# Output projection of tile pairs by Strassen's scheme: seven block products in place of eight

## The chip, the cores and the metric

The kernel runs on the 8 cores of one Trainium2 chip. Each core takes one of the 8 prompt sequences (2048 tokens) and 128 of the 1024 sample tokens, with all weights; no data passes between cores. The metric is the device time in microseconds of the slowest core.

## The reference

A trunk of four layers. Each layer normalises its input, projects it to nine column groups, mixes them in three head groups, and projects the mixed 2048 columns back to 1024, normalises and adds:

```
def trunk_layer(x, ...):
    h = rmsnorm(x, pre_g)
    proj = h @ w_in                                   # 1024 -> 6400 columns
    u, v, z_a, p, z_b, xc, bg, cg, z_c = split(proj)
    a_out = u * (tril(w_s) @ rmsnorm(v, v_g) + b_s)   # chunks of 128 tokens
    b_out = ((window_mean(p) - p) @ w_pg) * pool_scale
    c_out = bg * conv3(cg * xc)                       # causal, width 3
    mix = concat([a_out * silu(z_a), b_out * silu(z_b), c_out * silu(z_c)])   # 2048 columns
    out = mix @ w_out                                 # 2048 -> 1024
    return x + rmsnorm(out, post_g)
```

The states of pool and convolution and the normalised v rows of the sample tokens are outputs too.

## The kernel before

A core has 17 token tiles of 128 (16 prompt, 1 sample). They are worked in three groups per layer, g = 0, 1, 2, of 6, 6 and 5 tiles, so there are 12 passes (layer outermost). A group is split into two spans, `si_` 0 and 1, of 3 and 3 tiles (2 and 3 in the last group, where the sample tile is the last one). A pass has these stages, in program order on every engine:

- `pool_phase`: 8 jobs for p, copied out of PSUM by ScalarE (`p_evict`).
- `v_phase`: one job of two banks per tile.
- `a_phase`: 6 heads, with the pooling gates zb from the third head on.
- `c_phase`: 6 chunks c. For each chunk and span there are four jobs of 8 matmuls on TensorE (zc, cg, xc, bg: `in_job`, line 608, 384 columns each, one PSUM bank each), then on ScalarE and VectorE: silu and copy, the product cg*xc into `pw`, a first tap on ScalarE (line 941), two taps on VectorE, and two products, the last of which writes row 10+c of `mix`.
- the output projection: `out_job` per tile, 2 halves x 16 matmuls of 512 columns with a 128-column block of `mix` (stationary) and `wout` (moving), into two banks (line 724). ScalarE squares and sums, GpSimd makes the reciprocal root, VectorE scales (`post`) and adds to `xs`. One tile later `norm_to_hd` normalises the new row for the next layer. `out_last` is the split form for the very last tile.

Every engine takes its instructions in program order. `emit` adds semaphore waits from the tracked readers and writers of each buffer (`Res`): a read waits for the last write, a write for all readers, on VectorE also for VectorE's own results. PSUM banks are handed out in rotation over 8 (`alloc_banks`), and so is the scratch `scr` (10 slots). `mix` has one `Res` per row k and span (`R_mix[k][si_]`), `wout` one per piece of two rows k.

The weights `w_in` come through a ring of 18 slots (`ring_try_alloc`, GpSimd's DMA queue, with a cast to bf16); a slot is refilled when its last job is emitted. `w_out` is loaded in 8 pieces in the first group of each layer. `hook(c)` of `c_phase` is called after chunk c has been emitted, the last time before the output projection.

The wait of the output projection before stands in this line of `out_job`: it names the span of its own tile only.

```
emit(PE, ojob, reads=[R_mix[k][si_] for k in range(16)] + R_wout,
     writes=[bank_res[b], bank_res[b + 1]])
```

Of the kernel before, what the change touches and what calls it, by code (L numbers as in the profile page):

```python
# [157 lines left out]
def build_nc():  # L158
    nc = bass.Bass("TRN2", target_bir_lowering=False)
# [37 lines left out]
    with ExitStack() as es:  # L197
# [255 lines left out]
        def setup_pool():  # L453
# [3 lines left out]
            for gi in range(4):  # L457
                emit(DVE, lambda v_, gi=gi: v_.memset(pbuf[:, gi, 0:PH], 0.0), writes=[R_pbuf[gi]])
# [7 lines left out]
        def fill_pe(k):  # L466
# [81 lines left out]
        def t_job(j, s, on_dve=False):  # L548
# [8 lines left out]
            emit(PE, tr, reads=[R_hin[s], R["cid"]], writes=[bank_res[b]])  # L557
            if on_dve:
# [6 lines left out]
        def v_job(g, l, j):  # L565
# [652 lines left out]
```

How the kernel before makes its waits and increments, by code:

```python
def emit(q, fn, reads=(), writes=(), dsem=None, extra=()):  # L112
# [15 lines left out]
        add(w.w)  # L128
        for tok in w.r.values():
            add(tok)
    for tok in extra:
        add(tok)
    for k, (s, v) in deps.items():
        if q.is_pe and s is q.sem:
            continue
        if q.waited.get(k, 0) >= v:
            continue
        q.h.wait_ge(s, v)
        q.waited[k] = v
    ins = fn(q.h)
    if dsem is not None:
        dsem.count += 16
        ins.then_inc(dsem.sem, 16)
        tok = (dsem.sem, dsem.count)
    else:
# [12 lines left out]
def build_nc():  # L158
# [802 lines left out]
        def run_pass(pi):  # L961
# [51 lines left out]
                pb_[1] = p_matmul(g, l, 1, 0)  # L1013
                tj(4, 0)
                p_evict(g, 0, 0, pb_[0])
                pb_[2] = p_matmul(g, l, 2, 0)
                tj(5, 0)
                p_evict(g, 1, 0, pb_[1])
                pb_[3] = p_matmul(g, l, 3, 0)
                p_evict(g, 2, 0, pb_[2])
                p_evict(g, 3, 0, pb_[3])
                pw_ = wsched[(g, l)][("p", 3)].res[0].w
                SP.h.wait_ge(*pw_)
                SP.waited[id(pw_[0])] = pw_[1]
                setup_loads()
                emit(SP, lambda s_: s_.dma_start(out=icnt[:].rearrange("p a b -> p (a b)"), in_=icnt_d),
# [112 lines left out]
                    stage()  # L1139
            carry_over.extend(pend_norm)
        carry_over = []
        setup_pool()
        for pi in range(len(pass_list)):
            run_pass(pi)
        for dsm in all_dsems:
            if dsm.count:
                nc.sync.wait_ge(dsm.sem, dsm.count)
    return nc
```

## Time and profile before

| | |
|---|---|
| Median of 3 runs | 2023.31 us |
| Other two runs | 2022.31 us and 2426.75 us |
| Span of the profiled execution, slowest core | 2020.7 us (cores 2013.9 to 2020.7) |
| Mean granted clock, die 0 / die 1 | 0.998 / 0.997 |
| TensorE matmuls, busy | 2000.5 us (99%), 12305 instructions |
| VectorE busy | 1173.1 us (58%) |
| ScalarE busy | 626.9 us (31%) |
| GpSimd busy | 381.6 us (19%) |
| DMA | 307.96 MB, mean 152 GB/s |

The span is that of one profiled execution and is 2.6 us under the median of the runs. Busy time of TensorE counts matmuls whose ends are modelled; shares are means over stages that differ. The granted clock is in parts of full speed (2.4 GHz).

### The profile page before, as it was taken

The numbers are of one execution on the slowest core, as the hardware profiler recorded it, in microseconds if no ns is written. First come the engines' busy times: TensorE is split into PE (matmuls) and PEld (weight loads), VectorE is DVE, ScalarE is ACT, GpSimd is POOL, SyncE is SP. The second block draws the span as 40 slices with busy tenths as digits, with TensorE's granted clock in tenths as the row PEclk, the third lists the DMA queues.
The fourth block names the chain that finished last, engine by engine and source line by source line (L and its number), as shares of the span: only waits on it lengthen the run. The fifth ranks groups of instructions, "written<-read, shape, count | busy, mean of one in ns | idle before, by whom it ended". The sixth has DMA issues, their size and how long they took to land.

```text
span 2020.7 us, 37287 instructions; the slowest of 8 cores (2013.9 to 2020.7 us)
## 1 busy us (share of the span) xinstructions
PE 2000.5 (99%) x12305; PEld 1186.2 (59%) x12305; DVE 1173.1 (58%) x1941; ACT 626.9 (31%) x1560; POOL 381.6 (19%) x750
## 2 busy tenths in 40 slices
PE   8999999999999999999999999999999999999998
PEld 4654565576566466567556546646756655664674
DVE  3773854675665475476575556547657544653764
ACT  3332332323323223233332332323333222231231
POOL 2311310321311120131131022013113111101200
PEclk9999999999999999999999999999999999999999
DMA  9999896589698676839979768595988986666562
GB/s 201 191 198 189 191 203 100 165 146 189 179 173 141 157 144 104 151 114 182 190 173 163 119 160 162 89 160 120 191 178 173 158 109 173 105 109 145 104 125 76
DMA packets 156811, 307.96 MB, mean 152 GB/s; under 512 B 78160, under 2 KB 83536, under 8 KB 155088
## 3 DMA queue, kind: packets, MB, share of 16 engines
q0 software_dynamic: 47088, 174.64, 54.4%
q1 hardware_dynamic: 109392, 130.68, 23.8%
q8 instruction: 103, 1.69, 0.4%
q14 instruction: 84, 0.69, 0.1%
q10 hardware_dynamic: 144, 0.26, 0.0%
HBM read 407.91 MB, written 55.99 MB: 230 GB/s over the span
## 4 chain that ended last, share of the span: by engine, by line
PE 94%; DMA 3%; SPq 2%; issue 0%; DVE 0%; ACT 0%; POOL 0%; ACTq 0%; DVEq 0%; POOLq 0%
PE ps L608 62%; PE ps L724 21%; PE ps L576 9%; DMA sb_ring<-w_in 3%; SPq L526 2%; PE ps L855 1%; PE ps L702 1%; DMA sb_xs<-x_p 1%; PE ps L767 0%; DMA xd<-sb_xs 0%; DVE sb_scr L425 0%; ACT sb_scr L417 0%; PE ps L554 0%; DVE sb_xs L421 0%; ACT sb_pbuf L417 0%
## 5 line engine op out<-in xcount | busy, mean ns | idle before, releaser
L608 PE MATMUL ps<-sb_hT,sb_ring 128*128 128x384 bf16 (+1 forms) x8448 | 1324.9, 317 | 6.9 <-DMA sb_ring<-w_in 4.5
L608 PEld LDWEIGHTS ps<-sb_hT,sb_ring 128*128 128x128 bf16 x8448 | 824.0, 98 | 469.7 <-issue 10.7
L417 ACT ACTIVATE sb_scr<-ps 128x384 f32<-128x384 f32 (+2 forms) x665 | 371.8, 562 | 1056.6 <-PE ps L608 509.4
L724 PE MATMUL ps<-sb_wout,sb_mix 128*128 128x512 bf16 x2144 | 464.7, 379 | 0.0
L724 PEld LDWEIGHTS ps<-sb_wout,sb_mix 128*128 128x128 bf16 x2144 | 209.7, 98 | 251.7
L361 POOL DMA_DIRECT2D sb_ring<-w_in x284 | 153.1, 543 | 990.4 <-PE ps L608 632.1
L425 DVE SCALAR_TENSOR_TENSOR sb_scr<-sb_pw,sb_convw,sb_scr 128x384 f32<-128x384 f32 (+1 forms) x336 | 182.0, 542 | 144.9 <-ACT sb_ccarry L417 110.2
L421 DVE TENSOR_TENSOR sb_scr<-ps,sb_scr 128x384 f32<-128x384 f32 (+1 forms) x288 | 152.0, 530 | 97.1 <-PE ps L855 73.8
L421 DVE TENSOR_TENSOR sb_pw<-ps,sb_scr 128x384 f32<-128x384 f32 (+1 forms) x168 | 80.8, 481 | 177.1 <-PE ps L608 166.8
L425 DVE SCALAR_TENSOR_TENSOR sb_hout<-sb_xs,sb_stats,sb_pre_bc 128x1024 bf16<-128x1024 f32 x62 | 79.6, 1284 | 172.5 <-POOL sb_stats L436 172.5
L576 PE MATMUL ps<-sb_ring,sb_hT 128*128 128x512 bf16 (+1 forms) x1088 | 179.1, 326 | 0.0
L421 DVE TENSOR_TENSOR sb_mix<-sb_scr 128x384 bf16<-128x384 f32 (+1 forms) x288 | 158.7, 551 | 31.0 <-DVE sb_scr L421 1.4
L434 POOL TENSOR_SCALAR sb_stats<-sb_stats 128x1 f32<-128x1 f32 x203 | 61.5, 303 | 598.5 <-ACT sb_scr L417 593.7
L941 ACT ACTIVATE sb_scr<-sb_pw,sb_convw 128x384 f32<-128x384 f32 (+1 forms) x168 | 93.1, 554 | 218.5 <-DVE sb_pw L421 188.0
L425 DVE SCALAR_TENSOR_TENSOR sb_scr<-ps,sb_stats,sb_post_bc 128x1024 f32<-128x1024 f32 x67 | 85.8, 1280 | 128.8 <-POOL sb_stats L436 128.8
L576 PEld LDWEIGHTS ps<-sb_ring,sb_hT 128*128 128x128 bf16 x1088 | 106.6, 98 | 72.1 <-issue 0.8
L436 POOL TENSOR_TENSOR sb_stats<-sb_stats,sb_neghalf 128x1 f32<-128x1 f32 x203 | 125.5, 618 | 30.9 <-POOL sb_stats L434 1.3
L421 DVE TENSOR_TENSOR sb_xs<-sb_xs,sb_scr 128x1024 f32<-128x1024 f32 x67 | 82.1, 1226 | 12.4 <-DMA sb_xs<-x_p 5.2
L425 DVE SCALAR_TENSOR_TENSOR sb_vn<-ps,sb_stats,sb_vg_bc 128x768 bf16<-128x768 f32 x68 | 69.0, 1015 | 32.5 <-POOL sb_stats L436 32.1
L417 ACT ACTIVATE sb_scr<-sb_xs 128x1024 bf16<-128x1024 f32 x66 | 69.3, 1050 | 46.6 <-DVE sb_xs L421 39.7
L421 DVE TENSOR_TENSOR sb_scr<-ps,sb_b_bc 128x384 f32<-128x384 f32 (+1 forms) x168 | 79.6, 474 | 2.5
L421 DVE TENSOR_TENSOR sb_pw<-sb_pw 128x768 f32<-128x768 f32 (+6 forms) x96 | 70.9, 739 | 3.8
(60 smaller groups left out, 518.1 us busy)
## 6 DMA issues: line engine op xcount, KB each, us to landing
sb_ring<-w_in POOLq DMA_DIRECT2D x272, 512.0 KB, 11.0
xd<-sb_xs SPq DMA_DIRECT2D x51, 512.0 KB, 3.3
sb_xs<-xd SPq DMA_DIRECT2D x51, 512.0 KB, 12.5
sb_wout<-w_out POOLq DMA_DIRECT2D x32, 512.0 KB, 12.3
hd<-sb_hout SPq DMA_DIRECT2D x62, 256.0 KB, 3.5
sb_xs<-x_p SPq DMA_DIRECT2D x30, 512.0 KB, 14.9
sb_ring<-w_in POOLq DMA_DIRECT2D x12, 1024.0 KB, 10.1
y_p<-sb_xs SPq DMA_DIRECT2D x16, 512.0 KB, 2.9
```

What stands on the lines that cost most here:

```text
L361: emit(POOL, lambda g: g.dma_start(out=flat, in_=src), writes=res, dsem=ds, extra=[prev_tok] if prev_tok else [])
L417: return emit(ACT, lambda a: a.activation(out=out, in_=in_, func=func, scale=scale, **kw), reads=reads, writes=writes)
L421: return emit(DVE, lambda v: v.tensor_tensor(out=out, in0=in0, in1=in1, op=op), reads=reads, writes=writes)
L425: return emit(DVE, lambda v: v.scalar_tensor_tensor(out=out, in0=in0, scalar=scalar, in1=in1, op0=op0, op1=op1), reads=reads, writes=writes)
L434: emit(POOL, lambda g: g.tensor_scalar(out=col, in0=col, scalar1=EPS, scalar2=None, op0=ALU.add), reads=[R_stat[si]], writes=[R_stat[si]])
L436: emit(POOL, lambda g: g.tensor_tensor(out=col, in0=col, in1=neghalf[:], op=ALU.pow), reads=[R_stat[si], R["neghalf"]], writes=[R_stat[si]])
L526: emit(SP, lambda q: q.dma_start_transpose(out=hT[:, :, j * 128:(j + 1) * 128], in_=hd[t]), reads=[R_hd[t]], writes=[R_hT[j]], dsem=d_hT[j])
L576: ins = pe.matmul(ps[:, 512 * (b + bo):512 * (b + bo) + n], lhsT=hT[:, k, j * 128:(j + 1) * 128], rhs=W[f"v{bo}"].ap[:, k, 0:n], start=(k ...
L608: ins = pe.matmul(bank(b, N), lhsT=wa.ap[:, k, :], rhs=hT[:, k, j0 * 128:j0 * 128 + N], start=(k == 0), stop=(k == 7))
L702: emit(PE, lambda pe: pe.matmul(bank(b, N), lhsT=wpg[:, l * 4 + gi, :], rhs=dv, start=True, stop=True), reads=[R_mix[6 + gi][si_], R["wpg" ...
L724: ins = pe.matmul(bank(b + half), lhsT=mix[:, k, j * 128:(j + 1) * 128], rhs=wout[:, k, half * 512:(half + 1) * 512], start=(k == 0), stop ...
L941: emit(ACT, lambda a_, yv=yv, taps=taps: a_.activation(out=yv, in_=taps[0], func=AF.Copy, scale=cw[:, 0:1]), reads=[R_cx, R["convw"]], wri ...
```

## The change

For a pair of tiles (rows 1 and 2 of a 2x2 block matrix), with the 2048 columns of `mix` halved (A11, A12; A21, A22; rows k 0 to 7 and 8 to 15) and `wout` cut into four blocks (B11, B12; B21, B22), the eight block products are replaced by seven, in Winograd's form of Strassen's scheme. Each product is 8 matmuls of 512 columns. The sums on `wout` (T1, T2, T4 in the new tile `wt`, and B12-B22 in place) are made once per layer, those on `mix` (S1, S2, S4, and A21-A11 in place) once per pass. Groups of 6 tiles have three pairs; the group of 5 has two pairs, and its last tile is done with 32 matmuls as before, with S1 in place of one half of `mix`, since B12 has been replaced.

```diff
+        def sub_weights(i):                  # rows 2i, 2i+1 and 8+2i, 9+2i of wout
...
+            dve_tt(t1, b12, b11, ALU.subtract, reads=rd, writes=[R_wt[i]])
+            dve_tt(t2, b22, t1, ALU.subtract, reads=rd + [R_wt[i]], writes=[R_wt[i]])
+            dve_tt(t4, b21, t2, ALU.subtract, reads=rd + [R_wt[i]], writes=[R_wt[i]])
+            dve_tt(b12, b12, b22, ALU.subtract, reads=rd, writes=[R_wout[i]])
+        def sum_rows(g, i0, i1, q0, q1):     # rows i0..i1-1, pairs q0..q1-1
...
+            rm = [R_mix[k][x] for k in list(range(i0, i1)) + list(range(8 + i0, 8 + i1)) for x in range(2 if q1 > 1 else 1)]
+            wm = [R_mix[k][x] for k in range(i0, i1) for x in range(2 if q1 > 1 else 1)]
...
+                emit(DVE, lambda v: v.tensor_tensor(out=s1, in0=a21, in1=a22, op=ALU.add),
+                     reads=rm, writes=rs_, extra=ex)
+                dve_tt(a21, a21, a11, ALU.subtract, reads=rm, writes=wm)
+                dve_tt(s2, s1, a11, ALU.subtract, reads=rm + rs_, writes=rs_)
+                dve_tt(s4, a12, s2, ALU.subtract, reads=rm + rs_, writes=rs_)
+            if q1 > npair:                   # S1 alone for the single tile of the last group
+                dve_tt(...)
```

All these operands are bf16 in SBUF. They are emitted by the hooks of `c_phase`:

```diff
@@ c_phase, after the last product of chunk 5, span 0
+                    if c == 5 and si_ == 0:
+                        sum_rows(g, 7, 8, 0, 1)
@@ hook(c) of c_phase
+                if c == 3:
+                    sum_rows(g, 0, 6, 0, 3)
+                elif c == 4:
+                    sum_rows(g, 6, 7, 0, 3)
+                elif c == 5:
+                    sum_rows(g, 7, 8, 1, 3)
+                if g == 0:
+                    for i in ((0,), (1,), (2,), (3,))[c - 2] if pi and c > 1 else ((0, 1), (2,), (3,))[c - 3] if not pi else ():
+                        sub_weights(i)
```

The output projection of a pair q. Sums of products that two results share are copied from one bank to another by ScalarE or VectorE, and later products are added onto them with `start=False`. `open_bank` runs one small matmul into the columns of a bank that its last user did not write, so that the whole bank accumulates.

```diff
+            base = (st_bank[0] + 1) // 2 * 2 % 8
+            db = [base, (base + 6) % 8]
+            wb = (base + 2) % 8
+            da = (base + 4) % 8
+            for q in range(npair):
+                z1, y, z2, x, w = da, da + 1, db[q % 2], db[q % 2] + 1, wb + q % 2
+                product(x, a11, wout[:, 0:8, 0:512], rmix(k1, q) + r_k1, True)          # P1
+                finish_scale(0)
+                open_bank(z1)
+                act(bank(z1), bank(x), AF.Copy, ...)
+                product(w, sum12[:, 0, :, sl], wt[:, 0], [R_sum[q]] + R_wt, True)       # P2
+                act(scr[:, ws, :], bank(w), AF.Copy, ...)
+                finish_add(0)
+                finish_scale(1)
+                product(x, sum12[:, 1, :, sl], wt[:, 1], [R_sum[q]] + R_wt, False)      # P3
+                open_bank(y)
+                open_bank(z2)
+                dve_tt(bank(y), bank(x), scr[:, ws, :], ALU.add, ...)
+                finish_add(1)
+                finish_norm()
+                product(z1, a12, wout[:, 8:16, 0:512], rmix(k2, q) + r_k2, False)       # P4
+                product(x, a21, wout[:, 0:8, 512:1024], rmix(k1, q) + r_k1, False)      # P5
+                act(bank(z2), bank(x), AF.Copy, ...)
+                dve_tt(bank(x), bank(x), scr[:, ws, :], ALU.add, ...)
+                last_tok = product(y, sum4[:, :, sl], wout[:, 8:16, 512:1024], ...)     # P6
+                done.append([out_stats(da), 2 * q, None])
+                product(z2, a22, wt[:, 2], rmix(k2, q) + R_wt, False)                   # P7
+                done.append([out_stats(db[q % 2]), 2 * q + 1, None])
...
+            for i in range(len(done)):
+                finish_scale(i)
+                finish_add(i)
+            carry = [... norm_to_hd(s, t) for d in done] if norm_l else []
+            st_bank[0] = (base + 6) % 8 if nt % 2 == 0 else (base + 4) % 8
```

The labels P1 to P7 are added here. `r_k1` and `r_k2` are `R_wout[0:4]` and `R_wout[4:8]`, and `rmix` names the spans of a pair's tiles (span 0 for pair 0, both for pair 1, span 1 for pair 2). `finish_scale`, `finish_add` and `finish_norm` are the former `post` and `norm_to_hd` for the two tiles of the pair before; the x rows of later tiles are loaded in `finish_norm`.

To make room in SBUF: the ring has 16 slots in place of 18 (`NSLOT`); `wpg` holds one layer and is loaded per layer; the masks `c32` are bf16 and loaded by GpSimd's queue; `scarry` and `vstage` are gone (`histc` and an `xs` slot serve); S1 and S2 lie in `pbuf` and S4 in `vn`, so the 16 history columns of `pbuf` move to a tile `phist` (one more copy of 16 columns per p job of span 0); `dynamic_dma_scratch_size` is set to 4096. The pieces of `w_out` are loaded in the order 0, 4, 1, 5, 2, 6, 3, 7.

## Rows read from the trace of the kernel before

**Rows 1.** The page, busy time by engine: busy us (share) xinstructions.

```profile
PE 2000.5 (99%) x12305; PEld 1186.2 (59%) x12305; DVE 1173.1 (58%) x1941; ACT 626.9 (31%) x1560; POOL 381.6 (19%) x750
```

**Rows 2.** The page, chain that ended last, by engine.

```profile
PE 94%; DMA 3%; SPq 2%; issue 0%; DVE 0%; ACT 0%; POOL 0%; ACTq 0%; DVEq 0%; POOLq 0%
```

**Rows 3.** The page, groups by line: busy us, mean ns | idle before.

```profile
L724 PE MATMUL ps<-sb_wout,sb_mix 128*128 128x512 bf16 x2144 | 464.7, 379 | 0.0
```

**Rows 4.** Timeline, chunk 5 span 1 of pass 0 and first output tile: start, us, work [idle before].

```profile
158.39 0.56 DVE L421 TENSOR_TENSOR sb_pw<-ps,sb_scr 128x384 f32<-128x384 f32 x1 [1.36 <-PE ps L608]
...
159.35 20.88 PE L724 MATMUL ps<-sb_wout,sb_mix 128*128 128x512 bf16 x96
...
159.76 1.34 DVE L425 SCALAR_TENSOR_TENSOR sb_scr<-sb_pw,sb_convw,sb_scr 128x384 f32<-128x384 f32 x2 [0.81 <-ACT sb_ccarry L417]
...
161.02 0.55 DVE L421 TENSOR_TENSOR sb_scr<-ps,sb_scr 128x384 f32<-128x384 f32 x1
161.67 0.56 DVE L421 TENSOR_TENSOR sb_mix<-sb_scr 128x384 bf16<-128x384 f32 x1
166.57 1.02 ACT L417 ACTIVATE sb_scr<-ps 128x1024 bf16<-128x1024 f32 x1 [6.82 <-PE ps L724]
...
168.96 1.28 DVE L425 SCALAR_TENSOR_TENSOR sb_scr<-ps,sb_stats,sb_post_bc 128x1024 f32<-128x1024 f32 x1 [6.73 <-POOL sb_stats L436]
170.34 1.23 DVE L421 TENSOR_TENSOR sb_xs<-sb_xs,sb_scr 128x1024 f32<-128x1024 f32 x1
```

**Rows 5.** Timeline of DVE, pass 2 (5 tiles), chunks 4 and 5.

```profile
486.39 0.56 DVE L421 TENSOR_TENSOR sb_mix<-sb_scr 128x384 bf16<-128x384 f32 x1
486.87 0.42 DVE L421 TENSOR_TENSOR sb_pw<-ps,sb_scr 128x256 f32<-128x256 f32 x1
...
490.19 0.42 DVE L421 TENSOR_TENSOR sb_pw<-ps,sb_scr 128x256 f32<-128x256 f32 x1 [0.26 <-PE ps L608]
...
495.08 0.56 DVE L421 TENSOR_TENSOR sb_mix<-sb_scr 128x384 bf16<-128x384 f32 x1
```

**Rows 6.** Timeline of PE: output stage of pass 2 (it starts at 491.15).

```profile
491.15 34.70 PE L724 MATMUL ps<-sb_wout,sb_mix 128*128 128x512 bf16 x160
525.68 10.56 PE L608 MATMUL ps<-sb_hT,sb_ring 128*128 128x384 bf16 x64
```

**Rows 7.** Groups of DVE by form: busy us, mean ns | idle before.

```profile
L421 DVE TENSOR_TENSOR sb_xs<-sb_xs,sb_scr 128x1024 f32<-128x1024 f32 x67 | 82.1, 1226 | 12.4 <-DMA sb_xs<-x_p 5.2 <-DVE sb_scr L425 0.5
...
L421 DVE TENSOR_TENSOR sb_pw<-sb_pw 128x768 f32<-128x768 f32 x24 | 22.8, 952 | 0.7
...
L430 DVE COPY sb_hT<-ps 128x1024 bf16<-128x1024 bf16 x6 | 4.1, 686 | 4.2 <-PE ps L554 4.2
...
L421 DVE TENSOR_TENSOR sb_pw<-sb_pw 128x128 f32<-128x128 f32 x12 | 3.5, 289 | 0.8
...
L776 DVE TENSOR_TENSOR sb_scr<-ps,sb_post_bc 128x512 f32<-128x512 f32 x2 | 1.4, 688 | 2.1 <-ACT sb_scr L417 2.1
```

**Rows 8.** Timeline of PE, start of pass 1: a wait of 2.38 us.

```profile
211.13 4.17 PE L608 MATMUL ps<-sb_hT,sb_ring 128*128 128x384 bf16 x16 [2.38 <-DVE sb_scr L425]
```

**Rows 9.** Windows of 1 us behind that wait: busy by engine, granted clock, DMA share, GB/s.

```profile
211.00:212.00 1.00, 0.87 (x6) 0.57 (x7) 0.56 (x1) 0.00 (x0) 0.00 (x0) 1.00 0.37 141
212.00:213.00 1.00, 1.00 (x6) 0.54 (x5) 0.67 (x1) 0.18 (x1) 0.00 (x0) 0.65 0.02 8
213.00:214.00 1.00, 1.00 (x5) 0.47 (x4) 0.00 (x0) 1.00 (x3) 0.00 (x0) 0.50 0.46 193
214.00:215.00 1.00, 1.00 (x5) 0.46 (x3) 0.00 (x0) 0.91 (x3) 0.73 (x2) 0.50 0.81 332
215.00:216.00 1.00, 1.00 (x4) 0.40 (x3) 0.77 (x1) 0.91 (x3) 0.81 (x3) 0.64 0.00 0
216.00:217.00 1.00, 1.00 (x7) 0.47 (x5) 1.00 (x2) 0.27 (x1) 0.91 (x2) 1.00 0.00 0
```

**Rows 10.** Loads and stores of x rows, output stage of pass 6 (1155 to 1195).

```profile
DMA to landing us min/median/max: 2.9/3.8/4.7
```

More of the change, by code:

```diff
@@ L456, in setup_pool @@
             emit(POOL, lambda g_: g_.memset(czero[:], 0.0), writes=[R["czero"]])
-            for gi in range(4):
-                emit(DVE, lambda v_, gi=gi: v_.memset(pbuf[:, gi, 0:PH], 0.0), writes=[R_pbuf[gi]])
+            emit(DVE, lambda v_: v_.memset(phist[:], 0.0), writes=[R["phist"]])
         def warm_up():
@@ new lines, in open_bank, with product, f @@
+        def open_bank(b):
+            n0 = open_cols[b]
+            if n0 < 512:
+                emit(PE, lambda pe: pe.matmul(ps[:, 512 * b + n0:512 * (b + 1)], lhsT=wout[:, 8, 0:128],
+                                              rhs=wout[:, 8, 0:512 - n0], start=False, stop=True,
+                                              skip_group_check=True),
+                     reads=[R_wout[4]], writes=[bank_res[b]])
+                open_cols[b] = 512
+        def product(b, lhs, rhs, reads, first):
+            def f(pe):
+                for k in range(8):
+                    ins = pe.matmul(bank(b), lhsT=lhs[:, k, :], rhs=rhs[:, k, :],
+                                    start=first and k == 0, stop=(k == 7), skip_group_check=True)
+                return ins
+            if first:
+                open_cols[b] = 512
+            else:
+                assert open_cols[b] == 512
+            return emit(PE, f, reads=reads, writes=[bank_res[b]])
@@ L759, in out_last @@
+        def out_last(j, t, s, b, job):
             sa = [alloc_stat(), alloc_stat()]
@@ L764, in out_last @@
             for half in range(2):
-                def ojob(pe, half=half):
-                    for k in range(16):
-                        ins = pe.matmul(bank(b + half), lhsT=mix[:, k, j * 128:(j + 1) * 128],
-                                        rhs=wout[:, k, half * 512:(half + 1) * 512],
-                                        start=(k == 0), stop=(k == 15))
-                    return ins
-                emit(PE, ojob, reads=[R_mix[k][si_] for k in range(16)] + R_wout, writes=[bank_res[b + half]])
+                tok = job(half)
                 act(scr[:, ju, :].bitcast(BF16)[:, 0:512], bank(b + half), AF.Square, reads=[bank_res[b + half]],
```

238 lines of the change are left out of this document (162 added, 76 removed).

## The prediction

> **What bounds the kernel now.** I read the page first: TensorE's matmuls fill 99% of the span, the next engine, VectorE, 58% [rows 1], and the chain that ended last runs through TensorE for 94% [rows 2]. So a matmul taken away is worth its whole time, and any wait put in front of TensorE costs its whole time: there is no idle time on it to absorb one. Then the groups by line: the output projection's 2144 matmuls took 464.7 us, 0.217 us each (the 379 ns of the row is one matmul's length, not the distance to the next), with nothing idle before them [rows 3]. Last the timelines around the place where the new instructions are queued, because a 58% busy VectorE can still be the one that is late there.
>
> In chunk 5 of `c_phase` VectorE works behind TensorE. Pass 0's output projection begins at 159.35, while VectorE has the last product of chunk 5 done only at 161.67 + 0.56 = 162.23, that is 2.9 us later [rows 4]. Today nobody waits for it: the first tile needs span 0 alone. One span takes VectorE 158.39 to 161.67, then 0.48 to the next span's first product (the distance between a last and a first product without a wait, 486.39 to 486.87 [rows 5]): 3.76 us, of which 0.81 is a wait for ScalarE that stays whatever the backlog, since ScalarE's tap follows VectorE's product. TensorE's period for a span is 32 matmuls of 384 columns, 5.2 us. VectorE can make up 5.2 - 3.76 = 1.44 us per span, 2.9 per chunk. In the 5-tile group it can make up about 0.2 us per chunk: the only wait for TensorE in one is 0.26 us, and the last product ends 495.08 + 0.56 - 491.15 = 4.5 us after the output stage began [rows 5, 6].
>
> **Removed.** 32 pairs of tiles x 8 matmuls = 256 matmuls of 512 columns: 256 x 0.217 = 55.5 us, all of it on TensorE's path. Added on TensorE: `open_bank`, at most 4 short matmuls in each of 12 passes, an estimated 3 us (48 x 128 of 512 columns x 0.217 is 2.6).
>
> **The sums on VectorE, and the wait at P1.** P1 reads rows 0 to 7 of `mix` in span 0, but `sum_rows(g, 7, 8, 1, 3)`, emitted after chunk 5, writes A21 - A11 into row 7 and names both spans. So P1 waits for the second instruction of this last block, and with it for everything queued on VectorE since chunk 3. In a group-0 pass P1 also reads `wout` 0:4, and `sub_weights(3)` writes B12 - B22 there as its last instruction, behind the sums: P1 waits for all of it.
>
> Price of one sum: two SBUF inputs in float32 took 0.289 us for 128 elements, 0.952 for 768 and 1.226 for 1024, that is 0.155 + 1.046 ns per element. No instruction of the trace adds two bf16 tensors; the bf16 copy of 1024 took 0.686 [rows 7], 0.155 + 0.52 ns per element. I take the second (it is the row with the same element type) and keep the first as the other end; nothing excludes less, so I bound it below by the fixed part. Each waits for the one before, 0.10 us more (161.02 + 0.55 to 161.67 [rows 4]).
>
> The Trainium skill's VectorE: DVE Perf Modes (The perf-mode tier table) gives a tensor_tensor twice the float32 rate when all of it is bf16 in SBUF, and no more. By it the sum is the one I take; at the float32 rate the same sum would be 104 us larger.
>
> - Group 1, per pass: chunk 3, 4 x (1.35 + 0.10) = 5.8; chunk 4, 4 x 0.455 = 1.8; in chunk 5, 4 x 0.32 = 1.3; last block to P1, 2 x 0.39 = 0.8: 9.7 us. Four spans make up 5.8. P1 waits 2.9 + 9.7 - 5.8 = 6.8 us.
> - Group 0: the same, and S2 and S4 of the last block 0.8, and a piece of `sub_weights`, 4 x (0.686 + 0.10) = 3.1, at each of chunks 2 to 5; that at chunk 2 is made up except 0.3. P1 waits 6.8 + 0.8 + 0.3 + 3 x 3.14 = 17.3 us. The first pass has all four pieces from chunk 3 on: 20.2 us. Where the backlog passes what 8 banks give (about two spans), a part of it shows as waits inside chunks 4 and 5; the total is VectorE's.
> - Group 2: sums of 1536 elements and one of 768, 4.9; then 1.9, 1.3 and 0.6; 8.7 less 0.4 made up, on a base of 4.5: 12.8 us.
>
> Over the trunk: 3 x 17.3 + 20.2 + 4 x 6.8 + 4 x 12.8 = 150 us. At the float32 rate the waits are 13.0, 32.4 (first pass 35.2) and 17.4: 254 us. With the fixed part alone the blocks shrink to about half and the total to some 95 us.
>
> **The end of the stage.** The last pair's second result lies in banks base and base+1, and the next pass's third p job takes base. Today a tile's scale starts 2.68 us after its last matmul (tile end 159.35 + 6.93 = 166.28 to 168.96 [rows 4]), and the banks of the last tile are six jobs away. Now, from P7's end: P6 ended 1.73 before, so scale 0 runs 0.95 to 2.23, its add to 3.56, scale 1 to 4.94. The third p job wants the bank after two jobs, 2.6: a wait of 2.4 us, in the 8 passes with 6 tiles: 19 us.
>
> **Inside the stage.** A pair lasts 7 x 1.73 = 12.1 us. In it VectorE has 2 x 1.28 + 2 x 1.23 for the pair before, 2 x 1.28 for `norm_to_hd`, and two 512-column adds of 0.69 [rows 4, 7]: 9.0 us. By the order written, the first add (needed by P5 at 6.9) is done at 6.1 and the second (needed by the square after P7 at 12.4) at 11.9. It fits, barely; I count nothing. It hangs on the x rows being there: their load is now issued one pair ahead, but a load landed within 2.9 to 4.7 us in this stage [rows 10], so 4 us behind `norm_to_hd` is early enough. Cover gone: 1 to 3 us per pair, up to 60.
>
> **The clock.** After the 2.38 us wait at pass 1's start the granted clock went to 0.5 (the 1.2 GHz level) for some 3.4 us, with the windows' shortfall 0.35 + 0.5 + 0.5 + 0.36 = 1.7 us [rows 8, 9]. The 12 waits at P1 are all longer, those at the stage's end as long; I count all of the first and half of the second, 16 x 1.7 = 27 us. Bounds: none, 0; all 20 and some inside, 40.
>
> **The rest.** Two ring slots less, loads of `wpg` per layer, `phist` copies (32 of 16 columns were there before), the other masks: nothing, as long as TensorE waits rather than the DMA queue. Cover gone (DMA waits at pass starts): 5 us per group-0 pass, 20 us.
>
> **Sum.** -55.5 + 3 + 150 + 19 + 27 = +144 us on the span of 2020.7, which lies 2.6 us under the median: 2023.3 + 144 = 2167 us, 7% slower.
>
> **The rivals.**
> 1. The sums are hidden. VectorE is idle 42% of the time, and if P1 starts as freely as the first tile did, only the 55.5 us, the 3 and the stage's end remain: 2023 - 55.5 + 3 + 19 = 1990 us; with that end covered too, 1971. It speaks for it that the busy shares leave room. Against: the queue is in order, and VectorE is 2.9 us late already with no sums. The point from which it decides: the mean wait at P1 under (55.5 - 22) / 12 = 2.8 us makes the kernel faster.
> 2. Sums at the float32 rate: -55.5 + 3 + 254 + 19 + 27 = 248, 2271 us. For it: every tensor_tensor row in the trace has that rate. Against: each has a float32 operand.
> 3. Partly hidden (sums near their fixed part, no clock falls): -55.5 + 3 + 95 + 19 = 62, 2085 us.
> 4. The change doesn't save: the matmuls of a product with changing banks run apart. At 0.25 in place of 0.217 the 1792 of the pairs would lose 59 us, on top of the forecast 2226.
>
> **How the numbers follow.** Forecast and its surroundings (2110 to 2235, rival 4 among them) 0.62; rival 2 0.10; rival 3 (2064 to 2110) 0.08; rival 1, 0.20, of it 0.07 under 1983. Two per cent of 2023, 40 us, is about what a measurement can tell from no change. Slower by over 2%: 0.80; within: 0.13; faster: 0.07. The range leaves out rival 1 alone: 2070 to 2280.
>
> **What would show it.** A wait of TensorE before the first matmul of each output stage, released by VectorE: near 7, 17 and 13 us in groups 1, 0 and 2. VectorE without a wait for TensorE from chunk 3 on. A sum of 2304 elements at 1.35 us (2.56 for rival 2). A wait of 2.4 us before the third p job, released by the scale of a tile. Steps of 0.217 us within products and 1792 + 128 of them, with half clock behind each long wait. The prediction is wrong if the P1 waits are short, which would mean that VectorE made up more than 1.44 us per span, or if the pairs last much more than 12.1 us.

## The result and the profile after

The changed kernel took 2173.31 us (median of 4 runs, 2171.54 to 2174.88), the kernel before 2021.47 to 2023.31 (median 2022.31) in the same comparison: a ratio of 1.0754, 95% interval 1.074 to 1.0767, 7.5% slower. The forecast was 2167 us within 2070 to 2280. The profiled execution has a span of 2172.5 us, and all eight cores show the same mean granted clock, 0.961 to 0.963, where the kernel before has 0.997 to 0.998. In some executions, of the kernel before and of most of the experiments, cores of one die ran at a lower clock than the others; those executions are left out below, and where an interval still holds one of them, I go by the lower times.

The page of the changed kernel: busy time by engine, the chain that ended last, and the group that now carries the waits (busy us, mean ns | idle before). The shared helpers have moved by some lines: a job's matmuls are L621 (L608 before), the products L788 (L724), `dve_tt` L431 (L421), the scales L435 (L425).

```profile
PE 1980.4 (91%) x12097; PEld 1167.9 (54%) x12097; DVE 1358.4 (63%) x2318; ACT 675.7 (31%) x1656; POOL 396.8 (18%) x753
...
PE 80%; DVE 10%; issue 5%; DMA 2%; ACT 2%; POOL 1%; DVEq 0%; ACTq 0%; POOLq 0%
...
L788 PE MATMUL ps<-sb_wout,sb_mix 128*128 128x512 bf16 x768 | 196.2, 410 | 140.2 <-DVE sb_mix L431 75.3
```

Against [rows 1] and [rows 2]: TensorE has 208 matmuls fewer (256 left out, 48 short ones of `open_bank` added) and is busy only 20 us less, at 91% in place of 99%. The 5 points by which VectorE's share rose (58% to 63%) say little; the chain says more: VectorE holds 10% of it where it held none. The group that had no idle time before it [rows 3] now has 140.2 us.

The same core's waits of TensorE (engine, line waited for: us in total, times, longest):

```profile
PE ps L788 <- DVE sb_mix L431: 75.3, 8, 12.0
PE ps L788 <- DVE sb_wout L431: 64.9, 4, 16.5
PE ps L621 <- DVE sb_scr L435: 20.8, 11, 2.5
PE ps L621 <- DVE sb_scr L431: 7.1, 12, 1.1
...
PE ps L621 <- DVE sb_pw L431: 2.3, 1, 2.3
```

Twelve waits in front of a product, one per pass: eight for `mix` (groups 1 and 2), four for `wout` (group 0). They stand at P1, as TensorE's timeline shows (start, us, work [idle before]), here with the one at the end of pass 0's stage:

```profile
183.37 3.37 PE L788 MATMUL ps<-sb_wout,sb_mix 128*128 128x512 bf16 x8 [16.48 <-DVE sb_wout L431]
...
210.97 3.62 PE L788 MATMUL ps<-sb_wt,sb_pbuf 128*128 128x512 bf16 x16
...
219.60 1.89 PE L788 MATMUL ps<-sb_wt,sb_mix 128*128 128x512 bf16 x8
221.32 2.76 PE L621 MATMUL ps<-sb_hT,sb_ring 128*128 128x384 bf16 x16
...
226.17 5.09 PE L621 MATMUL ps<-sb_hT,sb_ring 128*128 128x384 bf16 x20 [2.08 <-DVE sb_scr L435]
...
366.11 3.57 PE L788 MATMUL ps<-sb_wout,sb_mix 128*128 128x512 bf16 x8 [7.39 <-DVE sb_mix L431]
...
532.01 3.57 PE L788 MATMUL ps<-sb_wout,sb_mix 128*128 128x512 bf16 x8 [11.68 <-DVE sb_mix L431]
```

Two things are to be seen. A pair runs in one piece: P2 to P7 from 210.97 to 221.32 are 48 matmuls in 10.35 us, 0.216 us each. And P1 behind each long wait takes 3.37 to 3.57 us for 8 matmuls, where 8 at full speed take 1.89. The granted clock (the column after POOL's busy time) says why; windows of 1 us:

```profile
183.00:184.00 1.00, 0.63 (x2) 0.29 (x3) 0.11 (x1) 0.00 (x0) 0.00 (x0) 0.50 1.48 25
...
185.00:186.00 1.00, 1.00 (x4) 0.42 (x3) 0.00 (x0) 0.00 (x0) 0.00 (x0) 0.50 2.24 190
186.00:187.00 1.00, 1.00 (x6) 0.43 (x5) 0.00 (x0) 0.12 (x1) 0.00 (x0) 0.80 1.47 27
187.00:188.00 1.00, 1.00 (x7) 0.47 (x5) 0.00 (x0) 0.47 (x1) 0.00 (x0) 1.00 1.19 27
```

TensorE comes out of the 16.48 us wait at 0.50, the 1.2 GHz level, and is back at 2.4 GHz some 3 us later. To price this for a whole execution I took every such window of a core, multiplied TensorE's busy time by what its clock lacked of 1.00, and added up: 3.4 us in the kernel before, 31.4 in the changed one, both on the slowest core; the eight cores of the changed kernel lie between 28.5 and 34.0. This sum is called the clock's shortfall below.

VectorE's timeline ahead of that P1 (pass 0, chunk 5, from the block of chunk 4 on) is the cause in one view:

```profile
168.64 0.69 DVE L431 TENSOR_TENSOR sb_wout<-sb_wout 128x1024 bf16<-128x1024 bf16 x1
169.25 0.55 DVE L431 TENSOR_TENSOR sb_pw<-ps,sb_scr 128x384 f32<-128x384 f32 x1
170.61 1.34 DVE L435 SCALAR_TENSOR_TENSOR sb_scr<-sb_pw,sb_convw,sb_scr 128x384 f32<-128x384 f32 x2 [0.81 <-ACT sb_ccarry L427]
...
174.35 0.56 DVE L431 TENSOR_TENSOR sb_pw<-ps,sb_scr 128x384 f32<-128x384 f32 x1
175.72 1.34 DVE L435 SCALAR_TENSOR_TENSOR sb_scr<-sb_pw,sb_convw,sb_scr 128x384 f32<-128x384 f32 x2 [0.81 <-ACT sb_ccarry L427]
...
178.65 0.29 DVE L766 TENSOR_TENSOR sb_pbuf<-sb_mix 128x256 bf16<-128x256 bf16 x1 [0.46 <-DVE sb_mix L431]
179.04 0.29 DVE L431 TENSOR_TENSOR sb_mix<-sb_mix 128x256 bf16<-128x256 bf16 x1
...
180.04 0.68 DVE L431 TENSOR_TENSOR sb_wt<-sb_wout 128x1024 bf16<-128x1024 bf16 x1
...
182.42 0.69 DVE L431 TENSOR_TENSOR sb_wout<-sb_wout 128x1024 bf16<-128x1024 bf16 x1
```

TensorE had its last job of chunk 5 done at 166.9; VectorE then still had both spans of chunk 5 to work off, with the 0.81 us gap for ScalarE in each as before [rows 4], no wait for TensorE anywhere, and the last block behind them. P1 starts at 183.37, 0.26 us after the write of `wout` that is the last instruction of the queue. Its other operand, row 7 of `mix`, was written at 179.33.

### The profile page after: what moved, and what is told of

Its sections match the earlier page's. It is cut to its first block, busy times and chain, and to the rows that moved or that the text cites. A ratio compares the mean times of both kernels' runs of the same rounds, so it can differ in the third digit from the quotient of the medians.

```text
span 2172.5 us, 37920 instructions; the slowest of 8 cores (2165.3 to 2172.5 us)
## 1 busy us (share of the span) xinstructions
PE 1980.4 (91%) x12097; PEld 1167.9 (54%) x12097; DVE 1358.4 (63%) x2318; ACT 675.7 (31%) x1656; POOL 396.8 (18%) x753
## 4 chain that ended last, share of the span: by engine, by line
PE 80%; DVE 10%; issue 5%; DMA 2%; ACT 2%; POOL 1%; DVEq 0%; ACTq 0%; POOLq 0%
PE ps L621 51%; PE ps L788 19%; PE ps L587 8%; DVE sb_scr L435 3%; DMA sb_ring<-w_in 2%; DVE sb_mix L431 2%; DVE sb_wt L431 1%; DVE sb_scr L431 1%; DVE sb_pw L431 1%; PE ps L1020 1%; ACT sb_scr L427 1%; DVE sb_pbuf L766 1%; PE ps L718 1%; DVE sb_pbuf L431 1%; POOL sb_stats L446 1%
## 5 line engine op out<-in xcount | busy, mean ns | idle before, releaser
L621 PE MATMUL ps<-sb_hT,sb_ring 128*128 128x384 bf16 (+1 forms) x8448 | 1327.2, 317 | 32.7 <-DVE sb_scr L435 20.8
L621 PEld LDWEIGHTS ps<-sb_hT,sb_ring 128*128 128x128 bf16 x8448 | 822.1, 98 | 500.3 <-issue 43.2
L427 ACT ACTIVATE sb_scr<-ps 128x384 f32<-128x384 f32 (+4 forms) x697 | 386.6, 562 | 722.0 <-PE ps L621 451.1
L788 PE MATMUL ps<-sb_wout,sb_mix 128*128 128x512 bf16 x768 | 196.2, 410 | 140.2 <-DVE sb_mix L431 75.3
L435 DVE SCALAR_TENSOR_TENSOR sb_scr<-sb_pw,sb_convw,sb_scr 128x384 f32<-128x384 f32 (+1 forms) x336 | 182.0, 542 | 146.7 <-ACT sb_ccarry L427 110.9
L431 DVE TENSOR_TENSOR sb_scr<-ps,sb_scr 128x384 f32<-128x384 f32 (+1 forms) x288 | 152.2, 530 | 100.9 <-PE ps L1020 76.7
L788 PEld LDWEIGHTS ps<-sb_wout,sb_mix 128*128 128x128 bf16 x768 | 77.3, 103 | 239.6 <-issue 164.5
L444 POOL TENSOR_SCALAR sb_stats<-sb_stats 128x1 f32<-128x1 f32 x203 | 69.1, 341 | 715.4 <-ACT sb_scr L427 713.6
L431 DVE TENSOR_TENSOR sb_mix<-sb_scr 128x384 bf16<-128x384 f32 (+1 forms) x288 | 159.0, 552 | 30.4 <-DVE sb_scr L431 0.6
L431 DVE TENSOR_TENSOR sb_pw<-ps,sb_scr 128x384 f32<-128x384 f32 (+1 forms) x168 | 80.6, 480 | 117.8 <-PE ps L621 107.5
L431 DVE TENSOR_TENSOR ps<-ps,sb_scr 128x512 f32<-128x512 f32 x64 | 44.7, 698 | 157.0 <-PE ps L779 99.7
L446 POOL TENSOR_TENSOR sb_stats<-sb_stats,sb_neghalf 128x1 f32<-128x1 f32 x203 | 132.2, 651 | 30.7 <-POOL sb_stats L444 0.9
L435 DVE SCALAR_TENSOR_TENSOR sb_scr<-ps,sb_stats,sb_post_bc 128x1024 f32<-128x1024 f32 x67 | 85.8, 1281 | 63.8 <-POOL sb_stats L446 63.8
L788 PE MATMUL ps<-sb_wt,sb_pbuf 128*128 128x512 bf16 x512 | 122.6, 394 | 0.0
L435 DVE SCALAR_TENSOR_TENSOR sb_hout<-sb_xs,sb_stats,sb_pre_bc 128x1024 bf16<-128x1024 f32 x62 | 79.5, 1282 | 54.0 <-POOL sb_stats L446 54.0
L435 DVE SCALAR_TENSOR_TENSOR sb_vn<-ps,sb_stats,sb_vg_bc 128x768 bf16<-128x768 f32 x68 | 69.1, 1016 | 54.5 <-POOL sb_stats L446 54.2
L427 ACT ACTIVATE ps<-ps 128x512 f32<-128x512 f32 x64 | 37.2, 582 | 201.8 <-PE ps L779 99.9
L788 PEld LDWEIGHTS ps<-sb_wt,sb_pbuf 128*128 128x128 bf16 x512 | 51.8, 102 | 66.0 <-issue 12.7
```

The source lines that it names most:

```text
L427: return emit(ACT, lambda a: a.activation(out=out, in_=in_, func=func, scale=scale, **kw), reads=reads, writes=writes)
L431: return emit(DVE, lambda v: v.tensor_tensor(out=out, in0=in0, in1=in1, op=op), reads=reads, writes=writes)
L435: return emit(DVE, lambda v: v.scalar_tensor_tensor(out=out, in0=in0, scalar=scalar, in1=in1, op0=op0, op1=op1), reads=reads, writes=writes)
L444: emit(POOL, lambda g: g.tensor_scalar(out=col, in0=col, scalar1=EPS, scalar2=None, op0=ALU.add), reads=[R_stat[si]], writes=[R_stat[si]])
L446: emit(POOL, lambda g: g.tensor_tensor(out=col, in0=col, in1=neghalf[:], op=ALU.pow), reads=[R_stat[si], R["neghalf"]], writes=[R_stat[si]])
L621: ins = pe.matmul(bank(b, N), lhsT=wa.ap[:, k, :], rhs=hT[:, k, j0 * 128:j0 * 128 + N], start=(k == 0), stop=(k == 7))
```

## The experiments

Four kernels keep the kernel's loads as they are. The six behind them read hT with plain loads in place of transposing ones; their own control says what that is worth. Each ratio is to the kernel before, with its 95% interval.

**1. No sums.** The output is not the reference's: all operand sums on VectorE are left out, the products read the first tile and zeroed weight sums.

```diff
-                product(w, sum12[:, 0, :, sl], wt[:, 0], [R_sum[q]] + R_wt, True)
+                product(w, mixv[:, 0:8, 0, 0, :], wt[:, 0], [R_sum[q]] + R_wt, True)
...
-                if c == 3:
-                    sum_rows(g, 0, 6, 0, 3)
...
```

> Leaves out every sum on VectorE (all of sum_rows and sub_weights); the seven products of a pair, the bank copies and everything else stay, with rows 0 to 7 of the first tile and a zeroed wt in place of the sums, so the output is not the reference's. Theory (VectorE's queue from chunk 3 on is what TensorE waits for at P1): the 12 waits before P1 (140 us) and the 7 us of short waits in chunks 4 and 5 vanish, and with them most of the half-clock stretches behind them; left are -55.5 us of matmuls, 3 us of short ones, about 21 us at the stage's end and some 14 us of half clock behind it: 2023 - 55.5 + 3 + 21 + 14 = about 2005 us. Rival (the seven products in changing banks cost the time themselves, or a projection by pairs starts late for another reason): more than 2080 us, with waits left before P1.

Measured 2008.1 us (2006.71 to 2010.85), 0.9939 [0.9922, 0.9956]. The waits for VectorE at P1 are gone and those at the stage's end stay:

```profile
PE ps L623 <- DVE sb_scr L435: 20.2, 11, 3.3
PE ps L790 <- ACT ps L427: 6.2, 3, 3.5
```

So 165 us of the distance to 2173 hang on the sums, and what is left of the change is worth 0.6%, not 2.7% (55.5 of 2023). The rest goes to the stage's end and the clock: against the floor (run 9) this kernel has the 20.2 us of waits and 14 us more shortfall (17.2 against 3.1), which is the 34 us between the two times.

**2. The sums alone.** Every sum stays at its place in the queue, but writes beside `mix` and `wout`; the projection is done tile by tile with 32 matmuls, as before.

```diff
-            dve_tt(b12, b12, b22, ALU.subtract, reads=rd, writes=[R_wout[i]])
+            dve_tt(t4, b12, b22, ALU.subtract, reads=rd, writes=[R_wt[i]])
...
-                dve_tt(a21, a21, a11, ALU.subtract, reads=rm, writes=wm)
+                dve_tt(s4, a21, a11, ALU.subtract, reads=rm, writes=rs_)
```

> Keeps every sum on VectorE in its place in the queue (A21 - A11 and B12 - B22 are written beside instead of in place, nothing reads the sums), and does the projection as the kernel before, tile by tile with 32 matmuls. Theory (a full queue, whoever reads the sums): the first tile waits for the last product of chunk 5, span 0, which is queued behind the sums of chunks 3 and 4; by the sum of the prediction less what stands behind that product (5.8 us in group 1, 9.7 in group 0, 6.9 in group 2) the waits are about 1, 7.5 (first pass 10) and 6 us, 60 us in all, and half clock behind the 8 longer ones 14 us: 2023 + 74 = about 2097 us. Rival (P1 waits only because it reads what the last sums write): no wait at the stage's start, 2023 to 2035 us.

Measured 2106.63, 2109.95 and 2127.46 us, 1.0477 [1.0389, 1.0565]. The waits at the projection (L867):

```profile
PE ps L867 <- DVE sb_pbuf L431: 22.0, 3, 7.4
PE ps L867 <- DVE sb_mix L431: 21.5, 8, 4.2
PE ps L621 <- DVE sb_scr L431: 7.8, 12, 1.1
PE ps L867 <- DVE sb_vn L431: 7.3, 1, 7.3
```

The sum of these is 58.6, the clock's shortfall 22.4, 19 more than before, and TensorE's other waits are 18.5 us against 11.5: 2020.8 (the kernel before in this comparison) + 58.6 + 19 + 7 = 2105. By the two lower times the sums cost 86 to 89 us, where 74 were expected, even when no product reads them, through the products of VectorE queued behind them. That speaks against rival 1 by itself, since here no added operand is read.

**3. Other banks for the last pair.** The stage ends with the next pass's rotation set to begin behind bank base + 2.

```diff
-            st_bank[0] = (base + 6) % 8 if nt % 2 == 0 else (base + 4) % 8
+            st_bank[0] = (base + 2) % 8
```

> One edit: the next pass takes its banks from base + 2 on, which the last pair leaves early, in place of base + 6 (base + 4 behind a group of 5). Theory: the third p job no longer waits for the scale of the last tile: the 20.8 us of such waits and about 1.3 us of half clock behind each of 8 go: 2173 - 21 - 10 = about 2142 us. Rival (it only moves the wait, to ScalarE's copies of p or to the v jobs): under 8 us gained.

Measured 2148.81, 2154.11 and 2170.59 us, 1.0678 [1.0608, 1.0748]. The waits of a job (L621) released by a scale (L435) have vanished from the list; those at P1 stand, 75.5 and 62.2 us. By the two lower times that is 19 to 25 us back for one line, which is the 20.8 us of the waits. The mean clock stays at 0.960 to 0.964: in the changed kernel these waits hardly ever cost the clock (7 of the 64 waits of 2.1 to 2.5 us on its eight cores), so of the 31 us expected the 10 for the clock were hardly there to be had.

**4. Busy waiting.** Ahead of P1 TensorE runs 56, 26 or 44 matmuls (groups 0, 1, 2) into a bank that is free.

```diff
+            nfill = (56, 26, 44)[g]
+            def filler(pe):
+                for _ in range(nfill):
+                    ins = pe.matmul(bank(db[0] + 1), lhsT=wout[:, 8, 0:128], rhs=wout[:, 8, 0:512],
+                                    start=True, stop=True)
+                return ins
+            emit(PE, filler, reads=[R_wout[4]], writes=[bank_res[db[0] + 1]])
```

> Adds matmuls of 512 columns that nobody reads before P1 (56 in group 0, 26 in group 1, 44 in group 2: 12.1, 5.6 and 9.5 us at full clock), into a bank that P1 clears, with no wait of their own; they fit into the wait. Theory (the clock falls while TensorE waits and P1 and what follows run at 1.2 GHz): P1 starts no earlier, but at full clock, and 1.7 to 2 us are saved 12 times: 2173 - 22 = about 2151 us. Rival (the half clock costs nothing, since VectorE is what the stage waits for anyway): 2173 us, or more if the added matmuls run past the wait.

Measured 2159.89, 2163.78, 2164.6 and 2189.2 us, 1.0735 [1.0654, 1.0817]: by the three lower times 9 to 13 us less, by the cores some 15 (median span of die 0 2152.8, against 2168.4), where 22 were expected. The timeline of TensorE (core 1, as all that follows of this run) shows that the edit did its part where the rest of the wait is short, and not where 3.9 us were left:

```profile
521.77 1.89 PE L788 MATMUL ps<-sb_wout,sb_mix 128*128 128x512 bf16 x8 [2.08 <-DVE sb_mix L431]
...
704.67 3.17 PE L788 MATMUL ps<-sb_wout,sb_mix 128*128 128x512 bf16 x8 [3.94 <-DVE sb_wout L431]
```

In all eight passes of groups 1 and 2 P1 takes 1.89 us; in the four of group 0 it takes 2.76 to 3.57. The shortfall of this core falls from 31.2 to 14.1 (on cores 0, 2 and 3 it is 17.7 to 22.1), and about half of what is left stands at the stage's end of group 1: it costs the clock in all four passes, at a wait of 2.52 us that in the changed kernel did so in one of them on this core (last section). So the 7 us that are missing are not a smaller price of a clock fall: falls are left at P1 of group 0, and others have appeared at the stage's end.

**5 and 6. Controls for the plain loads.** In both kernels hT is not transposed, so the output is not the reference's; neither is that of the next four.

```diff
-            emit(SP, lambda q: q.dma_start_transpose(out=hT[:, :, j * 128:(j + 1) * 128], in_=hd[t]),
+            emit(SP, lambda q: q.dma_start(out=hT[:, :, j * 128:(j + 1) * 128],
+                                           in_=hd[t].rearrange("p (k t) -> p k t", k=8)),
```

The kernel before with them:

> A control: the kernel before, except that the 62 loads of the normalised rows into hT are plain copies of the same bytes in place of transposing ones (the transposition is left out, so the output is not the reference's). The loads are issued a whole output stage ahead of their use. Theory: they are not on TensorE's path, 2018 to 2026 us. If it is outside that, the three that follow are read against each other alone.

The changed kernel with them:

> A control: the changed kernel with the same plain loads (the transposition is left out). Theory: 2165 to 2178 us, the same 12 waits at P1 of about 140 us together.

Measured: 2019.6 to 2020.9 us, 1.0 [0.9989, 1.0012], for the first; 2171.58 us for the second (a single run, without an interval; its cores 2163.7 to 2170.3). The transposition lies off the path in both, so the four kernels below can be read against the two.

**7. The block names the span it writes.** The last block is emitted for pairs 1 and 2, yet names span 0 too; now a block for the first pair alone names span 0, one for the others span 1.

```diff
-            wm = [R_mix[k][x] for k in range(i0, i1) for x in range(2 if q1 > 1 else 1)]
+            wm = [R_mix[k][x] for k in range(i0, i1) for x in ((0,) if q1 == 1 else (1,) if q0 else (0, 1))]
```

> g0_control with one edit: a block of sums names the span whose tiles it writes (A21 of pairs 1 and 2 are tiles 3 and 5, span 1), so P1 no longer waits for the block behind chunk 5, only for that of pair 0 in the middle of chunk 5. Theory: P1 is released a span and two sums earlier: 3.8 + 0.8 us in group 1, about 5.0 + 0.6 in group 2; group 0 stays, since there P1 waits for sub_weights(3), the last in the queue. 4 x 4.6 + 4 x 5.6 = 41 us under g0_control: about 2130 us. Rival (the time comes back at P2 or P5, which need the same queue): under 15 us gained.

Measured 2118.29 us (2115.99 to 2119.09), 1.048 [1.046, 1.0501]: 53 to 55 us back, where 41 were expected. The waits in the list:

```profile
PE ps L789 <- DVE sb_wout L431: 64.2, 4, 16.2
PE ps L789 <- DVE sb_mix L431: 25.0, 7, 5.0
...
PE ps L789 <- DVE sb_pbuf L431: 2.2, 1, 2.2
```

and in pass 1

```profile
358.27 1.89 PE L789 MATMUL ps<-sb_wout,sb_mix 128*128 128x512 bf16 x8 [2.21 <-DVE sb_pbuf L431]
```

The eight waits for `mix` fall from 75.3 to 25.0 + 2.2, 48 us; the shortfall of the same core (3) falls from 31.4 to 24.4, 7 more: P1 of group 1 now runs at full speed, and three of the stage's ends cost the clock that didn't before. The rows make 55 of it, the times 53 to 55. On the eight cores the shortfall is 18.7 to 24.4. Those of group 0 don't move, for P1 waits there for `wout`. A third of the waits at P1 was thus a wait for data that P1 doesn't read.

**8. The sums spread.** One sum at a time is given out where VectorE waits for ScalarE in a span, two instructions of the weight sums behind each of several heads and one behind each span; the blocks of rows come two rows at a time (0 and 1 at the latest behind chunk 0, 2 and 3 behind chunk 1, 4 and 5 behind chunk 3), and the last block is put behind the first bank add of pair 0. With the edits of 3 and 7.

```diff
-                dve_tt(a21, a21, a11, ALU.subtract, reads=rm, writes=wm)
+                sumq.append(lambda: dve_tt(a21, a21, a11, ALU.subtract, reads=rm, writes=wm))
...
+                        pop(sumq)
...
+                    pop(subq)
...
+                if q == 0:
+                    sum_rows(g, 7, 8, 1, 3)
+                    pop(sumq, 99)
```

> g0_control with the same sums put elsewhere in VectorE's order: blocks of two rows, one sum at a time into the 0.8 us in which VectorE waits for ScalarE's tap in each span, the sums of wout one at a time from head 3 on and behind the spans, the block for pairs 1 and 2 of row 7 behind pair 0's first bank add; spans named as in g5_name_span, banks as in e3_exit_banks. Theory (the price was the place in the queue, not the amount of work): waits at P1 of about 4 us in the first pass, 1 to 3 us in the four of group 2, none elsewhere, none at the stage's end: 2023 - 55.5 + 3 + 15 = about 1985 us, 1.9% under the kernel before. Rival (VectorE has no room in these stages, and the same microseconds come back as waits inside the chunks): above 2040 us.

Measured 1993.99 and 1995.6 us, 0.9871 [0.9842, 0.99]: by its edit the same arithmetic, 178 us faster than the changed kernel with plain loads and 1.3% faster than the kernel before. Of the 178 us the banks of run 3 account for some 20 and the names of run 7 for some 54; the rest, about 100, is left for the spreading, if the three add up; the spreading alone has not been run. VectorE's timeline (core 4) shows where the sums went:

```profile
612.52 0.56 DVE L431 TENSOR_TENSOR sb_pw<-ps,sb_scr 128x384 f32<-128x384 f32 x1 [0.76 <-PE ps L622]
612.99 0.55 DVE L431 TENSOR_TENSOR sb_pbuf<-sb_pbuf,sb_mix 128x768 bf16<-128x768 bf16 x1
613.89 1.34 DVE L435 SCALAR_TENSOR_TENSOR sb_scr<-sb_pw,sb_convw,sb_scr 128x384 f32<-128x384 f32 x2 [0.34 <-ACT sb_ccarry L427]
```

The gap of 0.81 us is down to 0.34, and VectorE waits for TensorE again, 0.76 us in each span: it is no longer behind. What is left of TensorE's waits in front of products:

```profile
PE ps L796 <- DVE sb_wout L431: 9.7, 1, 9.7
PE ps L796 <- DVE sb_pbuf L431: 5.5, 5, 1.4
PE ps L796 <- ACT ps L427: 3.8, 4, 1.0
```

The 9.7 us are pass 0's, where I give out the weight sums too late. This version has not been measured with the transposing loads in place, so neither its time as a complete kernel nor its output is shown.

**9. The floor.** No sums, the banks of run 3 (the next pass's rotation; the stage's own last banks stay), plain loads; the output is as little the reference's as that of run 1. As in run 1, GpSimd zeroes `wt` at the start. It tells whether 256 matmuls fewer are worth what they should when nothing waits.

> Leaves out all operand sums on VectorE and reads hT untransposed (plain loads), so its output is not the reference's; the seven products read the first tile of span 0 and zeroed weight sums; the stage's last block product is put into banks base+2 and base+3. It is the floor under every placement of the sums: what 256 matmuls fewer are worth when neither a sum nor the stage's end waits. Theory: 2022 - 55.5 + 3 for the opened banks + a few us of other waits, some 1978 us, a ratio of 0.978; the run without sums before it (2008) still had 20 us of waits at the stage's end and a clock below that of the kernel before. Rival (the pairs themselves cost more than 12.1 us each, by changing banks and weight loads): 2000 or more, with steps above 0.217 us inside the products.

Measured 1974.44 us (1973.69 to 1975.66), 0.977 [0.9753, 0.9787]. The page:

```profile
PE 1947.7 (99%) x12097; PEld 1163.0 (59%) x12097; DVE 1215.1 (62%) x2050; ACT 680.2 (34%) x1656; POOL 410.9 (21%) x756
...
L791 PE MATMUL ps<-sb_wout,sb_mix 128*128 128x512 bf16 x1024 | 231.5, 379 | 0.0
```

TensorE is back at 99%, the mean length of a product's matmul at 379 ns as before [rows 3], and the distance between two is 0.216 us as in the changed kernel (8 matmuls from 173.18 to 174.91). Changing banks and operands cost the products nothing; rival 4 is out.

**10. The rest alone.** Everything of the change but the seven products, the sums and `open_bank`: the ring of 16 slots, `wpg` by layer, `phist`, the converted masks. The projection is that of the kernel before.

```diff
-NSLOT = 18
+NSLOT = 16
...
-        wpg = sb("wpg", [128, DEPTH * 4, 128], BF16)
+        wpg = sb("wpg", [128, 4, 128], BF16)
...
+        phist = sb("phist", [128, 4, PH], F32)
```

> Leaves out the transposition of hT as well (plain loads), so its output is not the reference's. It has everything of the change except the seven products, the sums and the opened banks: the ring of 16 slots in place of 18, wpg loaded by layer, phist and the converted masks, with the output projection as in the kernel before. Theory: nothing of it is on TensorE's path, 2018 to 2026 us, a ratio within 0.998 to 1.002. Rival: the smaller ring makes TensorE wait for w_in at the starts of passes, 2035 us or more with those waits released by DMA.

Measured 2024.18 us, 1.0003 [0.9972, 1.0035]. Two slots less cost nothing that this can tell; its waits for `w_in` are 7.2 us in all, against 7.5 in the first control.

## Why the prediction held, point by point

The rows of the profile account for the distance from the floor to the changed kernel: 1974.4 + 140.2 (P1) + 7.1 + 2.3 (inside chunks 4 and 5) + 20.8 (the stage's end) + 28.3 (the shortfall, 31.4 - 3.1 on the floor) = 2173.1 us; 2173.3 were measured. That it closes to 0.2 us is luck: TensorE's other waits, 13.3 us in the changed kernel and 16.7 on the floor, are not in it, and the shortfall differs by 5 us between cores.

- **The saving.** -55.5 + 3 = -52.5 predicted; the floor lies some 46 us under the kernel before (0.977 of 2020.6), 6 less. TensorE's busy time falls by 52.8 (2000.5 to 1947.7), so the term of 0.217 us per matmul holds; what is missing are waits, 16.7 us in all against 11.5 before. The longest of them, 7.15 us, comes from the floor's own edit: the zeroing of `wt` keeps GpSimd from the first row's statistics, VectorE's scale waits for those, and TensorE for the scale. TensorE's longest wait for such a scale is 2.27 us in the changed kernel.

```profile
2.41 10.80 POOL L469 MEMSET sb_wt<- 128x4096 bf16 x3
...
14.41 1.28 DVE L435 SCALAR_TENSOR_TENSOR sb_mix<-sb_xs,sb_stats,sb_pre_bc 128x1024 bf16<-128x1024 f32 x1 [12.61 <-POOL sb_stats L446]
...
15.96 1.01 PE L567 MATMUL ps<-sb_cstb,sb_mix 128*128 128x128 bf16 x8 [7.15 <-DVE sb_mix L435]
```

- **The price of a sum.** Taken from a bf16 copy [rows 7] for want of a row. VectorE's groups by form:

```profile
L766 DVE TENSOR_TENSOR sb_pbuf<-sb_mix 128x2304 bf16<-128x2304 bf16 x8 | 10.9, 1358 | 0.8
...
L431 DVE TENSOR_TENSOR sb_wt<-sb_wout 128x1024 bf16<-128x1024 bf16 x16 | 10.9, 683 | 0.0
...
L431 DVE TENSOR_TENSOR sb_mix<-sb_mix 128x128 bf16<-128x128 bf16 x16 | 3.6, 225 | 1.7
```

  1.358, 0.683 and 0.225 us, against 1.35, 0.686 and 0.22. Rival 2 would have 2.56, 1.23 and 0.289. This was the largest open term, 104 us, and the element type of the nearest row decided it; rival 3, which had the sums near their fixed part and no clock falls, is out with it. The Trainium skill's VectorE: DVE Perf Modes (The perf-mode tier table) gave the same: twice the float32 rate for a tensor_tensor that is all bf16 in SBUF. The trace agrees for the part that grows with the elements: 0.53 ns each (1.358 less 0.683 us, over 1280) against 1.046 in float32. With the fixed part 1024 elements take 0.683 us against 1.226 [rows 7], a factor of 1.8.
- **The wait at P1.** 150 predicted; 140.2 at P1 and 7.1 + 2.3 inside the chunks, 149.6 together. That a part would show there the step had said. By group: 6.8, 17.3 and 12.8 predicted, 7.0 to 7.4, 16.1 and 11.6 to 12.0 measured. In the first pass it was 20.2 against 16.5, with 3.3 us more as waits inside the chunks (157.71 and 160.23); the other passes of group 0 have 0.6 to 0.9 us there, and those of group 2 0.9. With these no pass is off by more than 0.6 us. Run 7 confirms which writes P1 waits for, by moving one of them alone; run 2 that the backlog, and no reading of the sums, is the mechanism.
- **The stage's end.** 8 x 2.4 = 19 predicted for the 6-tile passes; 20.8 in 11 waits. Eight are 2.1 to 2.5 us; the three others, 0.8 each behind group 2 (572.43), had been left out. Run 3 takes all of it away with the bank.
- **The clock.** 27 predicted, 28 more shortfall measured (31.4 against 3.4). The total is right, its parts are not: I took 12 x 1.7 at P1 and 4 x 1.7 at the stage's ends. By the windows the twelve P1 cost 1.5 to 3.0 each on this core, 27.5 in all (24.8 to 28.2 on the eight), mostly more than the 2.38 us wait that priced them [rows 8, 9], though not by their length: 1.5 to 2.3 in group 0 (16 us), 1.9 to 2.3 in group 1 (7 us), 2.6 to 3.0 in group 2 (12 us). Of the ends one alone (226.17) costs 1.7, where four were counted. That the two errors cancel is luck.
- **Inside the stage.** "It fits, barely; I count nothing": no wait stands inside any pair of the changed kernel on the core shown, and the add from PSUM took 0.698 us against 0.69.
- **Counted at nothing.** The ring, `wpg`, `phist`, the masks: 1.0003 in run 10, within 0.3% either way.
- **Rival 1** got 0.20, and its point of decision (a mean wait at P1 under 2.8 us) is what run 8 meets: 15.2 us of waits for VectorE in front of products, 1.3 per pass, and a faster kernel. The banks of run 3 cover the stage's end there, so its 1994 us stand against the rival's 1971, which is nearly the floor's 1974: some 20 us are not hidden even so. It was a matter of where the sums stand in the queue and of what they name, not of how much VectorE has to do: its busy time is 1355.6 us in run 8 and 1358.4 in the changed kernel.

What stays open: why the clock falls behind some waits of 2.5 us and not behind others.

## What to carry to other kernels

An engine at 58% can be the one that is late, and then work added to it comes out as waits of the others, but for what it can make up: read how far it lags at the point where its result is wanted, and how much it makes up per step (here 1.44 us of 5.2), before counting its idle share. Put such work into the waits that the engine has anyway, in pieces no longer than they are, and let each name only what it writes; the same 143 us of sums (VectorE's busy time over the floor's) cost 178 us in blocks that name too much (199 over the floor, less the 21 of the stage's end), some 54 less once each block names its own span, and 20 spread. When a scheme reuses banks in a new order, follow the rotation over the stage's end: one line for the last pair's banks was worth 20 us.

## What the runs showed of the hardware

The clock doesn't follow the length of a wait alone. In run 4 the stage's end of pass 1 has a wait of 2.52 us, released by the same line as in the changed kernel. Timeline and windows of run 4 (core 1):

```profile
397.98 4.28 PE L621 MATMUL ps<-sb_hT,sb_ring 128*128 128x256 bf16 x19 [2.52 <-DVE sb_scr L435]
...
398.00:400.00 2.00, 2.00 (x10) 1.30 (x11) 1.25 (x2) 0.61 (x3) 0.00 (x0) 0.50 0.43 168
```

and the changed kernel behind its wait of that length in the same pass, on core 3 (409.74) and then on core 1 (402.40), in one execution:

```profile
410.00:412.00 2.00, 2.00 (x17) 1.41 (x15) 1.01 (x2) 0.90 (x4) 0.00 (x0) 1.00 0.38 150
...
404.00:406.00 2.00, 2.00 (x9) 1.00 (x8) 0.17 (x1) 2.00 (x6) 0.22 (x1) 0.50 0.64 262
```

The same wait at the same place, and nine or ten matmuls in 2 us behind it in two cases, seventeen in the third. How often it happens differs by kernel: of the waits of 2.1 to 2.5 us at the stage's end the clock fell behind 7 of 64 in the changed kernel (eight cores), and behind 25 of 48 in run 4 (the six cores whose clock was undisturbed). At P1 of run 4 waits of 1.31 to 2.37 us cost nothing on core 1, while three of 2.02 to 2.37 us cost 1.5 to 1.6 each on core 0. So removing one fall can bring about another, and the gain of such an edit is to be read from the shortfall of the whole execution, on more than one core, not from the place of the edit.
